# Hybrid decoder layer on eight cores: splitting the second value panel ahead of the copies and the dilated scores, and loading the first output panel into the keys' slot

## The chip, the cores and the metric

The kernel runs on one Trainium2 chip with eight cores. Each core computes its own 64 of the 512 tokens (and the keys and values of all tokens ahead of them), and no core talks to another. The time is device time in microseconds of the slowest core. The time before is the median of three timed runs. A profile comes from one further execution, in which the hardware profiler also records the cores.

## The reference, cut to what matters

```python
hn = _rmsnorm(h, g_pre_mix)
proj = hn @ w_in                                  # 1024 -> 3346 columns
o_nsa = _nsa(q, kc, vc, ks, vs, kw, vw, gates)    # compressed, selected and window attention
o_dil = _dilated(dq, dk, dv)                      # three groups with steps 1, 4 and 16
o_hg  = _hgrn2(hq, hf, hi, hg)                    # gated linear recurrence
h = h + _rmsnorm(concat([o_nsa, o_dil, o_hg]) @ w_out, g_post_mix)
u = square(relu(_rmsnorm(h, g_pre_mlp) @ w_up))   # 1024 -> 4096
h = h + _rmsnorm(u @ w_down, g_post_mlp)          # 4096 -> 1024
gate = sigmoid(_rmsnorm(h, g_ple) @ w_ple_gate)
h = h + (p @ w_ple_proj) * gate
```

All of it is in float32, with 512 tokens and one layer.

## The kernel before

**Weights come as panels.** All weights are cut into 59 panels of 1 MB (128 partitions x 2048 float32), numbered in the order of their use. Names for the numbers: `P_K` (9) holds keys, `P_C0` and `P_C1` (10 to 13) the compression, `P_DK` (14) and `P_D0` (15) dilated keys and values, `P_VA` (16) and `P_VB` (17) the two value panels, `P_OUT` (18 to 21) the output projection, then `P_PLE` (22), 16 panels up (23 to 38), 16 down (39 to 54) and 4 gate panels (55 to 58). The hardware moves them in the order in which SyncE issues them (function `load`), on one queue, one behind the other.

**Slots.** There are 9 ring slots, and 13 more places that come free in the course of the kernel. A panel in `FIRST_IN` goes into the extra place of the same position, and waits for the semaphore that stands for that place in `FREED`; the others go into the ring slot that was used longest ago, and wait until the panel that was there has been read. A panel of the tuple `SPLIT` has been read when `lo_done` has counted it, any other one when `w_used` has. SyncE issues strictly in order, so a load that waits holds back every later load. Before the change `P_OUT` goes into the first extra place (free at `hgo_mm`), and `P_OUT + 1` into ring slot 7, which held `P_K`. Ring slot 6 holds `P_VB`, and panel 27 (an up panel) is loaded there next; panels 28 and 29 wait for `vk_mm` 1.

**Splitting.** A projection in `SPLIT` runs on TensorE as three matmuls of float32r halves (`three`): high by high, high by low, low by high. ScalarE makes the high half of a panel (`hi`, line 394: a copy to float32r), VectorE the low one (`lo`, line 622: panel minus high half). W0 and W1 hold two panels each, so `hi(P_VB)` has to wait until TensorE has used `P_D0` (`w_used`), the panel two before it.

**Around the change.** The order on each engine is written out by hand. TensorE runs the second half of the `P_D0` job, then the first value tiles of `P_VA`, turns the near values DVT (lines 1172 and 1173, semaphore `dvt_mm`), makes the dilated scores in banks 4, 5 and 7 (lines 1179 to 1183, `s_mm` 3), waits until ScalarE has copied the turned near values into DV (`val_ev` 3, lines 541 and 542), and goes on with value tiles. The first use of the halves of `P_VB` comes after all of `P_VA`. VectorE adds the distance table to the dilated scores and takes their minimum (lines 826 and 828), and then makes `lo(P_VB)`.

**The small loads.** The distance table `tab` (1.4 MB) is loaded just behind the panel with number `FIRST_IN[0] - 1`, when `tr_mm` and `ad_done` have come, and the post-norm gains just behind `FIRST_IN[0]`.

Of the kernel before, what the change touches and what calls it, by code (L numbers as in the profile page):

```python
# [47 lines left out]
P_K, P_C0, P_C1, P_DK, P_D0, P_VA, P_VB = 9, 10, 12, 14, 15, 16, 17  # L48
P_OUT, P_PLE, P_UP0, P_UP1, P_DOWN, P_GATE = 18, 22, 23, 31, 39, 55
# [12 lines left out]
WARM = 18  # L62
SLOTS, EXTRA = 9, 13

FIRST_IN = (P_OUT,) + tuple(P_OUT + SLOTS + n for n in range(1, 13))
NBUF = 2

SCORED = {2: 3, 4: 5}
# [52 lines left out]
def build(nc, first, ones_in, twos_in, xo, pt, wst, gpre, gvec, gpost, pos, w2, ctab, lmask, cst, out):  # L121
# [3 lines left out]
    with ctx:  # L125
# [133 lines left out]
        for n in range(N_PANELS):  # L259
            if n <= P_KCV:  # L260
# [3 lines left out]
                continue  # L264
            s = SLOTS + FIRST_IN.index(n) if n in FIRST_IN else free.pop(0)
            free.append(s)
# [7 lines left out]
        def w_hi(n, a, b):  # L274
            return W0[:, SPLIT.index(n) % NBUF, a:b]

        def w_lo(n, a, b):
            return W1[:, SPLIT.index(n) % NBUF, a:b]
# [28 lines left out]
        def _(sp):  # L307
# [28 lines left out]
            for n in (P_HQ, P_HG, P_GT, P_K, P_Q, P_Q + 1, P_Q + 2, *range(P_C0, N_PANELS)):  # L336
                if n == FIRST_IN[3]:

# [3 lines left out]
                if n == P_GT:  # L342
# [5 lines left out]
                    sp.dma_start(ptr, pt).then_inc(S["ptr_in"], 16)  # L348
                if n == FIRST_IN[0] - 1:

                    sp.wait_ge(S["tr_mm"], 2)
                    sp.wait_ge(S["ad_done"], 1)
                    sp.dma_start(tab, ctab).then_inc(S["tab_in"], 16)
                if n == FIRST_IN[0]:

# [21 lines left out]
        def _(act):  # L377
# [7 lines left out]
            def hi(n):  # L385

                s = slot_of[n]
                act.wait_ge(raw_in[s], fill_of[n])
                k = SPLIT.index(n)
                if k == NBUF:  # L390
                    act.wait_ge(S["dual_mm"], 1)
                else:
                    act.wait_ge(S["w_used"], SPLIT[k - NBUF] + 1)
                nc.scalar.activation(w_hi(n, 0, PAN), ring[s], ACT.Copy).then_inc(S["hi_done"], 1)  # L394
# [127 lines left out]
            def turned(u):  # L522
                act.wait_ge(S["t_mm"], u + 1)
                nc.scalar.activation(PT[:, u, :, :], bank[6][:, :].rearrange("p (j n) -> p j n", j=TT),
                                     ACT.Copy).then_inc(S["t_ev"], 1)
# [11 lines left out]
            hi(P_VA)  # L537
            act.wait_ge(S["cs_arg"], 1)
            nc.scalar.activation(PC, PC, ACT.Exp, scale=-1.0).then_inc(S["cs_exp"], 1)
            act.wait_ge(S["dvt_mm"], 1)  # L540
            nc.scalar.activation(DV[:, 8, :], bank[1][:, 0:P], ACT.Copy)
            nc.scalar.activation(DV[0:OWN, 9, :], bank[1][0:OWN, P:2 * P], ACT.Copy).then_inc(S["val_ev"], 1)
            hi(P_VB)
            turned(0)
            act.wait_ge(S["s_ev"], 3)
            nc.scalar.activation(SRD, SRD, ACT.Exp, bias=mneg[:, 6:7], scale=-1.0, accum_out=den[:, 6:7]).then_inc(S["p_exp"], 1)
# [62 lines left out]
        def _(dve):  # L609
# [8 lines left out]
            def lo(n):  # L618

                k = SPLIT.index(n) + 1  # L620
                dve.wait_ge(S["hi_done"], k)
                V2.tensor_tensor(w_lo(n, 0, PAN), ring[slot_of[n]], w_hi(n, 0, PAN).bitcast(fp32),  # L622
                                 ALU.subtract).then_inc(S["lo_done"], 1)

            def scaled(ready, dst, src, scale):

                dve.wait_ge(*ready)
                V2.tensor_tensor(dst, src, scale, ALU.mult).then_inc(S["row_ev"], 1)
# [191 lines left out]
            V2.tensor_tensor(pc3, pc3, cstat[:, 0:3].unsqueeze(2).broadcast_to([P, NG, NCP]), ALU.subtract).then_inc(S["cs_arg"], 1)  # L820
            scaled((S["half_done"], 5), DK0, bank[0][:, 0:NEAR], R[:, NEAR0:SEQ])
            scaled((S["w_used"], P_D0 + 1), DVT, bank[1][:, 0:NEAR], R[:, NEAR0:SEQ])

            dve.wait_ge(S["s_mm"], 3)
            for n, (b, a, w, o) in enumerate(((4, 0, SEQ, 0), (5, SEQ, SEQ, 0), (7, 2 * SEQ, NEAR, 288))):
                link(V2.tensor_tensor_reduce(out=SRD[:, a:a + w], in0=tab[:, TB_D + a:TB_D + a + w], in1=bank[b][:, o:o + w],
                                             scale=1.0, scalar=3e38, op0=ALU.add, op1=ALU.min, accum_out=dmin[:, n:n + 1]))
            V2.tensor_reduce(mneg[:, 6:7], dmin, AX.X, ALU.min).then_inc(S["s_ev"], 1)
            lo(P_VB)
            dve.wait_ge(S["cs_exp"], 1)  # L830
            link(V2.tensor_reduce(cstat[:, 3:6], pc3, AX.X, ALU.add))
            link(V2.tensor_scalar(cstat[:, 3:6], cstat[:, 3:6], 1e-30, None, ALU.max))
# [653 lines left out]
```

## Time and profile before

| what | value |
| --- | --- |
| timed runs | 223.27 us median (222.41, 223.27, 223.43) |
| profiled execution, its own time | 221.23 us |
| its slowest core, first to last instruction | 219.4 us (cores 217.7 to 219.4) |
| TensorE busy on that core | 212.8 us (97%) |
| VectorE, ScalarE busy | 87.4 us, 81.0 us |
| DMA | 66.35 MB, mean 302 GB/s |
| chain that ended last | TensorE 81%, DMA 16% |

The profiled execution has 1.8 us outside the span of its slowest core, and is 2.0 us shorter than the median of the timed runs. TensorE is busy nearly throughout, and the 16 DMA engines too, except in two stretches in the middle. The chain that ended last is followed back from the last instruction, so it shows for one core which resource its end hung on.

### The profile page before, as it was taken

Reading aid. Unit: us, or ns where it says so; the run is one execution under the profiler, and the core shown is the slowest. Engines: PE = TensorE matmul, PEld = TensorE weight load, DVE = VectorE, ACT = ScalarE, POOL = GpSimd, SP = SyncE. Lnnn points to the kernel's source line nnn. Section 1 sums busy time; section 2 is a strip of 40 time slices with the busy share of each in tenths; the row PEclk is TensorE's granted clock in tenths of the full one; section 3 lists DMA queues with packets and bytes.
Section 4 is the critical chain, followed back from the end, with each engine's and each line's share of the span. In section 5 each row is a group of like instructions: output and inputs, shape, how many; then the busy total and the mean of one; then the engine's idle time right before and its main releaser. Section 6 shows DMA issues by size and latency. Waiting matters only on the chain.

```text
span 219.4 us, 3697 instructions; the slowest of 8 cores (217.7 to 219.4 us)
## 1 busy us (share of the span) xinstructions
PE 212.8 (97%) x1581; PEld 140.9 (64%) x1581; DVE 87.4 (40%) x183; ACT 81.0 (37%) x132; POOL 1.1 (1%) x10
## 2 busy tenths in 40 slices
PE   8899999999999999999999989999999999999994
PEld 8687779986977677796776868353333333333783
DVE  1389479996797241481953130040010010000422
ACT  4399589764320573334424340311011020000151
POOL 2000000000000000000000000000000000000000
PEclk9999999999999999999999999999999999999998
DMA  6999999999998599999099999999999999999971
GB/s 130 286 342 322 300 307 334 345 340 339 348 336 296 163 254 317 345 348 369 39 258 304 302 349 330 358 329 335 348 354 345 342 339 307 314 293 369 340 268 48
DMA packets 13184, 66.35 MB, mean 302 GB/s; under 512 B 1648, under 2 KB 2800, under 8 KB 7408
## 3 DMA queue, kind: packets, MB, share of 16 engines
q1 hardware_dynamic: 13024, 66.11, 91.1%
q8 instruction: 12, 0.20, 0.5%
q14 instruction: 4, 0.03, 0.1%
q10 hardware_dynamic: 144, 0.00, 0.0%
HBM read 65.85 MB, written 0.26 MB: 301 GB/s over the span
## 4 chain that ended last, share of the span: by engine, by line
PE 81%; DMA 16%; DVE 1%; ACT 1%; issue 1%; SPq 0%
PE bank L903 13%; PE bank L1329 13%; DMA arena<-wst 12%; PE bank L905 12%; PE bank L904 12%; PE bank L1226 9%; PE bank L935 4%; PE bank L1039 3%; DMA arena<-ones_in 3%; PE bank L1087 1%; PE bank L1113 1%; PE bank L1103 1%; PE bank L1378 1%; PE bank L948 1%; PE bank L1275 1%; PE bank L1018 1%
## 5 line engine op out<-in xcount | busy, mean ns | idle before, releaser
L903 PE MATMUL bank<-Xhi,W 128*128 128x512 f32 (+1 forms) x80 | 30.6, 383 | 1.0 <-DVE W L634 1.0
L1226 PE MATMUL bank<-arena 128*64 128x512 f32 x136 | 30.6, 595 | 0.8 <-issue 0.8
L905 PE MATMUL bank<-Xhi,W 128*128 128x512 f32 (+1 forms) x80 | 29.4, 367 | 0.0
L904 PE MATMUL bank<-Xlo,W 128*128 128x512 f32 (+1 forms) x80 | 29.3, 367 | 0.0
L903 PE MATMUL bank<-W,Xhi 128*128 128x256 f32 (+1 forms) x64 | 23.0, 359 | 0.0
L905 PE MATMUL bank<-W,Xlo 128*128 128x256 f32 (+1 forms) x64 | 21.6, 338 | 0.0
L904 PE MATMUL bank<-W,Xhi 128*128 128x256 f32 (+1 forms) x64 | 21.5, 336 | 0.0
L1226 PEld LDWEIGHTS bank<-arena 128*64 128x64 f32 x136 | 9.4, 137 | 17.9 <-issue 17.4
L903 PEld LDWEIGHTS bank<-Xhi,W 128*128 128x128 f32 x80 | 15.1, 188 | 5.5 <-issue 1.4
L859 DVE TENSOR_TENSOR arena<-bank,arena 128x256 f32<-128x256 f32 x2 | 0.8, 425 | 41.3 <-ACT arena L573 41.3
L905 PEld LDWEIGHTS bank<-Xhi,W 128*128 128x128 f32 x80 | 15.1, 189 | 2.6
L904 PEld LDWEIGHTS bank<-Xlo,W 128*128 128x128 f32 x80 | 15.1, 189 | 2.5 <-issue 0.2
L1329 PE MATMUL bank<-arena 128*64 128x512 f32 x64 | 14.7, 598 | 0.0
L1329 PE MATMUL bank<-late,arena 128*64 128x512 f32 x64 | 14.2, 592 | 0.0
L622 DVE TENSOR_TENSOR W<-arena,W 128x2048 fp32r<-128x2048 f32 x6 | 13.7, 2283 | 0.1
L903 PEld LDWEIGHTS bank<-W,Xhi 128*128 128x128 f32 x64 | 12.2, 190 | 1.9 <-issue 1.1
L905 PEld LDWEIGHTS bank<-W,Xlo 128*128 128x128 f32 x64 | 12.1, 190 | 1.4
L394 ACT ACTIVATE W<-arena 128x2048 fp32r<-128x2048 f32 x6 | 11.5, 1909 | 3.9 <-PE bank L905 3.4
L904 PEld LDWEIGHTS bank<-W,Xhi 128*128 128x128 f32 x64 | 12.2, 191 | 0.8
L573 ACT ACTIVATE arena<-bank 128x512 f32<-128x512 f32 x2 | 1.2, 597 | 26.4 <-PE bank L1226 26.4
L1329 PEld LDWEIGHTS bank<-late,arena 128*64 128x64 f32 x64 | 4.6, 137 | 9.1 <-issue 9.1
L880 DVE TENSOR_SCALAR arena<-bank,arena 128x512 f32<-128x512 f32 x2 | 1.5, 751 | 20.5 <-PE bank L1329 20.5
(223 smaller groups left out, 291.4 us busy)
## 6 DMA issues: line engine op xcount, KB each, us to landing
arena<-wst SPq DMA_DIRECT2D x42, 1024.0 KB, 19.4
late<-wst SPq DMA_DIRECT2D x14, 1024.0 KB, 20.4
arena<-twos_in SPq DMA_DIRECT2D x2, 1024.0 KB, 13.2
arena<-ones_in SPq DMA_DIRECT2D x3, 512.0 KB, 8.8
arena<-ctab SPq DMA_DIRECT2D x1, 1424.0 KB, 9.8
arena<-first SPq DMA_DIRECT2D x2, 256.0 KB, 3.1
arena<-gpost SPq DMA_DIRECT2D x2, 256.0 KB, 8.4
arena<-xo SPq DMA_DIRECT2D x1, 256.0 KB, 12.5
```

Source lines behind the costliest of these rows:

```text
L394: nc.scalar.activation(w_hi(n, 0, PAN), ring[s], ACT.Copy).then_inc(S["hi_done"], 1)
L622: V2.tensor_tensor(w_lo(n, 0, PAN), ring[slot_of[n]], w_hi(n, 0, PAN).bitcast(fp32), ALU.subtract).then_inc(S["lo_done"], 1)
L903: mm(dst, a[0], b[0], start=start, stop=False)
L904: mm(dst, a[0], b[1], start=False, stop=False)
L905: return mm(dst, a[1], b[0], start=False, stop=stop)
L935: ins = mm(dst[r, 0:w], X2[:, k, :], ring[slot_of[n]][:, k * w:(k + 1) * w], start=(k < 2), stop=(k >= KT - 2))
L948: ins = mm(dst[:, n * OWN:(n + 1) * OWN], src[:, n * P:(n + 1) * P], scale, start=True, stop=True)
L1018: ins = mm(bank[4 + lev // 4][r, o:o + HGC], KD7[r, c], QD7[r, c], start=True, stop=True)
L1039: ins = mm(bank[2 + b][o:o + 2 * NC, 0:HID], CT[b][:, m, :, :].rearrange("p k n -> p (k n)"), ring[slot_of[n + m // 8]][:, (m % 8) * HID:( ...
L1087: mm(bank[4][r, :], QT[r, g, :], T[r, 0, :], start=True, stop=True)
L1226: ins = mm(dst[half * OWN:(half + 1) * OWN, :], x, cols_of(n, o, o + 512), start=start, stop=stop)
L1329: ins = mm(bank[up_banks[h][b]][half * OWN:(half + 1) * OWN, :], XL[:, k, :], cols_of(n, c, c + 512), start=(i == 0), stop=(i == KT - 1))
```

## The change

Three edits. On ScalarE `hi(P_VB)` moves ahead of the wait for `dvt_mm` and the two copies into DV. On VectorE `lo(P_VB)` moves ahead of the wait for the dilated scores. In `FIRST_IN` the first entry becomes `P_OUT + 1`: now `P_OUT` goes into ring slot 7 (free when `P_K` has been split), and `P_OUT + 1` into the extra place that is free at `hgo_mm`. Since the table and the gains are placed by `FIRST_IN[0]`, the table is now issued behind `P_OUT` instead of ahead of it, and the gains behind `P_OUT + 1`. Panels 40 and 41 swap their slots in the same way as 18 and 19.

```diff
-FIRST_IN = (P_OUT,) + tuple(P_OUT + SLOTS + n for n in range(1, 13))
+FIRST_IN = (P_OUT + 1,) + tuple(P_OUT + SLOTS + n for n in range(1, 13))
...
             nc.scalar.activation(PC, PC, ACT.Exp, scale=-1.0).then_inc(S["cs_exp"], 1)
+            hi(P_VB)
             act.wait_ge(S["dvt_mm"], 1)
             nc.scalar.activation(DV[:, 8, :], bank[1][:, 0:P], ACT.Copy)
             nc.scalar.activation(DV[0:OWN, 9, :], bank[1][0:OWN, P:2 * P], ACT.Copy).then_inc(S["val_ev"], 1)
-            hi(P_VB)
             turned(0)
...
             scaled((S["w_used"], P_D0 + 1), DVT, bank[1][:, 0:NEAR], R[:, NEAR0:SEQ])
+            lo(P_VB)
 
             dve.wait_ge(S["s_mm"], 3)
...
             V2.tensor_reduce(mneg[:, 6:7], dmin, AX.X, ALU.min).then_inc(S["s_ev"], 1)
-            lo(P_VB)
             dve.wait_ge(S["cs_exp"], 1)
```

VectorE before, from the scaling of the near values (line 628) to the compressed softmax (line 831); line 622 is `lo(P_VB)`, the rows marked ISA are the table additions with a minimum:

```order
84 L628 TENSOR_TENSOR arena<-bank,arena 128x192 x2
85 L826 ISA arena<-arena,bank 128x512
...
89 L826 ISA arena<-arena,bank 128x192
90 L826 ISA arena 128x1
91 L828 TENSOR_REDUCE arena<-arena 128x1
92 L622 TENSOR_TENSOR W<-arena,W 128x2048
93 L831 TENSOR_REDUCE arena<-arena 128x3
```

The same place of VectorE after (lines 826 and 828 are now 827 and 829):

```order
84 L628 TENSOR_TENSOR arena<-bank,arena 128x192 x2
85 L622 TENSOR_TENSOR W<-arena,W 128x2048
86 L827 ISA arena<-arena,bank 128x512
...
90 L827 ISA arena<-arena,bank 128x192
91 L827 ISA arena 128x1
92 L829 TENSOR_REDUCE arena<-arena 128x1
93 L831 TENSOR_REDUCE arena<-arena 128x3
```

The subtraction over the whole panel moved ahead of seven instructions of the dilated scores. On ScalarE at the same place, as a difference (line 539 is the exponential of the compressed scores, 541 and 542 are the copies into DV, 524 is the copy of the first turned probabilities):

```order
 L539 ACTIVATE arena<-arena 128x96
-L541 ACTIVATE arena<-bank 128x128
-L542 ACTIVATE arena<-bank 64x128
 L394 ACTIVATE W<-arena 128x2048
+L542 ACTIVATE arena<-bank 128x128
+L543 ACTIVATE arena<-bank 64x128
 L524 ACTIVATE arena<-bank 128x512
```

The copy of the panel (line 394) moved ahead of two small copies. On SyncE's queue, as a difference (arena<-wst are panels, ctab is the table):

```order
-L323 DMA arena<-wst 128x2048 x12
+L323 DMA arena<-wst 128x2048 x13
 L353 DMA arena<-ctab 128x2848
 L323 DMA arena<-wst 128x2048
 L357 DMA arena<-gpost 128x512 x2
-L323 DMA arena<-wst 128x2048 x9
+L323 DMA arena<-wst 128x2048 x8
```

One panel more is issued ahead of the table, and one less behind the gains.

## Rows read from the trace of the kernel before

**Rows 1.** The page: its first line, and bandwidth in 40 equal slices of the span

```profile
span 219.4 us, 3697 instructions; the slowest of 8 cores (217.7 to 219.4 us)
...
GB/s 130 286 342 322 300 307 334 345 340 339 348 336 296 163 254 317 345 348 369 39 258 304 302 349 330 358 329 335 348 354 345 342 339 307 314 293 369 340 268 48
```

**Rows 2.** Cores: us from the first to the last instruction, mean granted TensorE clock

```profile
core 0: 219.3 us, clock 1.000
...
core 3: 218.2 us, clock 0.993
```

**Rows 3.** Chain that ended last, core 2: start us, us, what

```profile
186.64 27.41 DMA arena<-wst
```

**Rows 4.** Timeline of TensorE, core 0, gate panels: start us, us, instructions [idle before]

```profile
210.86 2.85 PE L1378 MATMUL bank<-late,arena 128*64 128x128 f32 x48
214.26 1.97 PE L1378 MATMUL bank<-arena 128*64 128x128 f32 x32 [0.55 <-DMA arena<-wst]
```

**Rows 5.** The same of core 5

```profile
210.38 2.85 PE L1378 MATMUL bank<-late,arena 128*64 128x128 f32 x48
213.03 1.95 PE L1378 MATMUL bank<-arena 128*64 128x128 f32 x32
```

**Rows 6.** The same of core 2

```profile
210.39 3.57 PE L1378 MATMUL bank<-late,arena 128*64 128x128 f32 x48
214.09 2.33 PE L1378 MATMUL bank<-arena 128*64 128x128 f32 x32
```

**Rows 7.** Windows, core 2: window, length, busy of PE PEld DVE ACT POOL, PEclk, DMA share, GB/s

```profile
107.00:108.00 1.00, 1.00 (x8) 0.87 (x7) 0.97 (x3) 0.01 (x1) 0.00 (x0) 1.00 0.00 0
...
110.00:111.00 1.00, 1.00 (x10) 0.54 (x4) 0.49 (x1) 0.00 (x0) 0.00 (x0) 1.00 0.84 287
...
137.00:209.00 72.00, 71.94 (x455) 28.36 (x451) 7.25 (x21) 8.40 (x19) 0.00 (x0) 1.00 1.00 336
...
212.00:213.00 1.00, 1.00 (x20) 1.00 (x18) 0.30 (x2) 0.88 (x4) 0.00 (x0) 0.81 0.56 221
```

**Rows 8.** Timeline of SyncE's queue, core 2: panel 17, the table, panels 18 and 27

```profile
53.32 0.33 SPq L323 DMA_DIRECT2D arena<-wst  x1
...
63.28 0.33 SPq L353 DMA_DIRECT2D arena<-ctab  x1
71.98 0.33 SPq L323 DMA_DIRECT2D arena<-wst  x1
...
107.80 0.33 SPq L323 DMA_DIRECT2D arena<-wst  x1
```

**Rows 9.** The page's DMA issues: count, KB each, median us from issue to landing

```profile
arena<-wst SPq DMA_DIRECT2D x42, 1024.0 KB, 19.4
...
arena<-ctab SPq DMA_DIRECT2D x1, 1424.0 KB, 9.8
```

**Rows 10.** Timeline of VectorE, core 2: first use of the table, near values, dilated scores, panel

```profile
87.16 0.69 DVE L790 CUSTOM_DVE_ANT_0 arena<-arena,bank 128x512 f32<-128x512 f32 x1 [0.23 <-PE bank L1088]
...
99.90 0.36 DVE L628 TENSOR_TENSOR arena<-bank,arena 128x192 f32<-128x192 f32 x1 [1.53 <-PE bank L905]
103.56 0.69 DVE L826 CUSTOM_DVE_ANT_0 arena<-arena,bank 128x512 f32<-128x512 f32 x1 [3.31 <-PE bank L1183]
...
105.49 2.28 DVE L622 TENSOR_TENSOR W<-arena,W 128x2048 fp32r<-128x2048 f32 x1
```

**Rows 11.** Timeline of ScalarE, core 2: first copy into DV, high half of panel 17

```profile
101.52 0.28 ACT L541 ACTIVATE arena<-bank 128x128 f32<-128x128 f32 x1 [3.10 <-PE bank L1173]
...
101.85 1.90 ACT L394 ACTIVATE W<-arena 128x2048 fp32r<-128x2048 f32 x1
```

**Rows 12.** Timeline of TensorE, core 2: value tiles behind val_ev 3; turn behind vk_mm 1

```profile
103.45 0.50 PE L903 MATMUL bank<-W,Xhi 128*128 128x512 f32 x1
...
107.44 0.60 PE L1103 MATMUL bank<-arena 128*128 128x128 f32 x4
```

**Rows 13.** Windows as in rows 7, the same stretch on core 0 and then on core 1

```profile
209.00:211.00 2.00, 2.00 (x44) 2.00 (x40) 0.28 (x1) 0.72 (x2) 0.00 (x0) 1.00 1.00 367
...
209.00:211.00 2.00, 2.00 (x43) 2.00 (x41) 0.16 (x1) 0.95 (x4) 0.00 (x0) 1.00 0.39 115
```

## The prediction, made before the changed kernel was timed

> **What bounds the kernel now.** I read the page first. The span of the slowest core is 219.4 us, and the bandwidth is above 290 GB/s in nearly all of the 40 slices, with a dip at slice 14 (163) and a hole at slice 20 (39) [rows 1]. TensorE has no such hole. So two streams run side by side, TensorE's work and the loading of panels, and the question is which of them a core ends on. The chain of waits of core 2 tells it for that core: its last link before the last gate panel's matmuls is one DMA, issued at 186.64 and landed 27.41 us later [rows 3]. A landing that late behind its issue says that the panel stood in a queue, so what matters is when the whole stream started its last unbroken stretch, and not this one issue.
>
> Then I compared the cores, because the chain of one core can mislead. On core 5 the last gate panel's matmuls follow the others without a gap: the 48 before them start at 210.38, the last 32 at 213.03, that is 2.65 us later [rows 5]. On core 0 the 48 start at 210.86 and the last 32 only at 214.26, with 0.55 us marked idle for a panel [rows 4]. On core 2 it is 210.39 and 214.09 [rows 6]. So cores 0 and 2 end on the DMA stream, and core 5 on TensorE. Cores 0 and 2 have the longest spans, 219.3 and 219.4; the next, core 3, has 218.2 [rows 1, 2].
>
> How far do they wait? By core 5's spacing of 2.65, core 0 could start its last 32 at 210.86 + 2.65 = 213.51, 0.75 us earlier than it did; core 2 at 213.04, 1.05 us earlier, or a little less, since its clock fell to 0.81 of full speed in that stretch [rows 7]. That is all that a faster stream can give in this execution, whatever its size: behind it stands TensorE, which has no other wait for a panel in the second half.
>
> The stream itself: from 137 to 209 the DMA engines are busy throughout, at 336 GB/s [rows 7], and a panel lands 19.4 us (median) after its issue [rows 9], so some six panels (1.05 MB at 336 GB/s is 3.1 us each) are queued at any time. The stream is last empty around 107 us (share 0.00 in 107:108) and runs again in 110:111 [rows 7]. What ended that hole is panel 27, issued at 107.80 [rows 8], just when VectorE's pass over panel 17 ended (105.49 + 2.28 = 107.77) [rows 10]. Everything behind 27 is served without a break. So the hole is worth its length to the stream's end, and the release of slot 6 decides it.
>
> **The change part by part.**
>
> *`hi(P_VB)` ahead of the copies into DV.* Same instruction, 1.90 us [rows 11]. It needs `w_used` of `P_D0`, the same event that VectorE's scaling of the near values waits for, and that starts at 99.90 [rows 10]. So it runs from 99.9 to 101.8. ScalarE was idle there for 3.10 us until the copies at 101.52 [rows 11]. The copies (0.43 us from 101.52 to the start of the panel at 101.85, less 0.1) now start at 101.8 instead of 101.5 and end near 102.3. Who waits for them is TensorE, whose value tiles behind `val_ev` 3 start at 103.45 [rows 12]: 1.1 us of room. Cost: zero; bounds 0 and +0.1.
>
> *`lo(P_VB)` ahead of the dilated scores.* Same instruction, 2.28 us [rows 10]. Its high half is ready at 101.8, so it runs from 101.8 to 104.1, and slot 6 is free 3.7 us earlier (107.8 - 104.1). VectorE sat idle for 3.31 us until the scores came at 103.56 [rows 10]; 2.9 of that are used now (99.90 + 0.36 + the wait, up to 103.56), and the pass sticks out by 104.1 - 103.56 = 0.55 us. Queued behind it on VectorE are the seven instructions of the dilated scores, then the compressed softmax and the scaling of the dilated probabilities. The scores are 0.55 late; ScalarE's exponential over them too; but the softmax behind is then about 1.7 early, since the 2.28 us no longer stand ahead of it. TensorE asks for these scores to be read only when it writes the next ones, behind the turn at 107.44 [rows 12], while they would be read by about 106.1. Cost: zero; bounds 0 and +0.1. Without the cover of that room it would be 0.55.
>
> *What the release triggers.* Panel 27 is issued at 104.1 instead of 107.80. It found the engines empty and they ran again within 2.3 us (110:111 is 0.84 busy), so the stream restarts at about 106.4 and serves 27 in 3.4 us, till 109.8. Panel 28 waits for `vk_mm` 1, which comes at 107.44, where the turn behind it starts [rows 12]; plus 2.3 it can be served at 109.8, just in time. Before, it was held back by 27. From there on the queue holds several panels, so the whole stream up to the end is earlier by 3.7 us at most; I take 3.5, between 3.7 and, if a small hole opens behind 27, 3.0. The last panel would land at 214.05 - 3.5 = 210.5, while TensorE wants it at 213.04 or later. The wait is gone with 2.5 us to spare, and what is late next is TensorE itself.
>
> *`P_OUT` into slot 7, ahead of the table.* Slot 7's keys are split long before, so the load is issued right behind panel 17's (53.32), instead of at 71.98 [rows 8]. SyncE waited there for the table's turn (63.28) anyway, so nothing on the queue is held. It fills the first hole (slice 14). But the stream has nothing to do with that time: panel 26 is then through up to a panel's 3.1 us sooner, and the engines stay empty until 27 is issued. Worth to the end: 0, with or without the other edit. It costs the table one panel of queue, 3.1 us: it landed 9.8 us after 63.28, at 73.1 [rows 8, 9], now at 76.2, and its first reader starts at 87.16 [rows 10]. Panel 19 takes the place at 71.98, and TensorE uses 19 only after 18, over 50 us later. Cost: zero, 11 us of room.
>
> *Sum.* In the profiled execution: stream -3.5 us at its end, of which the slowest cores can use 0.75 (core 0, 219.3 to 218.55) and up to 1.05 (core 2, 219.4 to about 218.4). The slowest is then core 0 at 218.55, just above core 3 at 218.2. That is 219.4 - 218.55 = 0.85 us off the span and off 221.23, giving 220.4.
>
> The timed runs are 2.0 us longer than the profiled one (223.27 against 221.23), and no row says in what. If that is outside, or is TensorE's, the gain stays 0.85. If part of it is waiting for panels, the gain is larger, up to the 3.5 of the stream. It cannot be smaller by that reason. I round up to 1.0: 223.27 - 1.0 = 222.3 us.
>
> Where the stream of a core ends depends on its neighbour as well. In 209:211 core 0 still loads at a share of 1.00, while core 1 has only 0.39 left [rows 13]: of the two, core 0 was served later by over 2 us. The Trainium skill, page "HBM Reference", section "Specifications (TRN2)", says that two cores share the bandwidth of one domain and that each gets about half when both stream. The trace agrees that two cores end apart and that one of them speeds up when the other is done (core 0 moves 367 GB/s in that stretch, core 2 336 on average before [rows 7, 13]), but not that the halves are equal. With equal halves the ends of cores 0 and 1 would meet about 1 us earlier than core 0's, and there would be no wait to remove.
>
> **The rivals.**
>
> *The stream is the bound in the timed runs by more than in this one.* For it: the timed runs are longer by 2.0 us, and cores end their loading over 2 us apart, which an execution could deal out worse. Against it: core 5 shows no wait for a panel at all here [rows 5]. The gain is then 0.85 plus the further waiting, 0.85 + 2.0 = 2.9 us: 220.4 us; at most 3.5: 219.8.
>
> *No wait to remove.* In an execution whose pairs share evenly, both cores of a pair end loading with TensorE ahead of neither; then the change moves only idle time of the queue, and the time stays at 223.3. The page named above is the rule that would give this. The rows of this execution speak against it for cores 0 and 2.
>
> *The clock falls earlier, and the kernel gets slower.* On core 2 TensorE's granted clock is 0.81 in 212:213, at the very end [rows 7], and 32 gate matmuls take 2.33 us there instead of 1.95 [rows 5, 6], 0.2 us more for each us of work. The rest of the kernel ran at 1.00, the 2.4 GHz level. If the loading, which now runs without the holes, brings that fall forward, each us by which it comes earlier costs 0.2. From 4 to 5 us earlier it takes back the gain of 0.85; slower by 1.1 us needs some 10 us. At 15 us earlier: 0.85 - 3.0, that is +2.1, 225.4 us. For it: nothing but that it happened once on one die; against it: from 137 to 209 the engines were as busy as they will be, at 1.00.
>
> *The change doesn't do what it says*, if `hi(P_VB)` cannot start at 99.9 because its panel is not there. It was issued at 53.32 [rows 8], 46 us before; I give it no chance of its own.
>
> **How the numbers follow.** A measurement of this kernel can tell about 0.5% (1.1 us) from no change, that is 222.15 on the fast side. The forecast (small wait removed, 0.85 to 1.3 us, 222.0 to 222.4) has a chance of 0.50, and three tenths of it lie beyond that bound. The larger wait has 0.33, all of it faster. No wait to remove has 0.10, the clock 0.07. So faster is 0.15 + 0.33 = 0.48, same 0.35 + 0.10 = 0.45, slower 0.07. The range takes in the larger wait down to 220.2 and no gain with the spread of the three timed runs, 223.5; what it leaves out is the slower rival and the end of the larger wait.
>
> **What the profile of the changed kernel would show.** Step by step: line 394's last instance at 99.9 and line 622's at 101.8; panel 27 issued at about 104.1; no hole near slice 14, and a hole between about 102 and 106.5 instead of 105 to 110; loading over at about 209 instead of 212.5; gate matmuls on cores 0 and 2 with no idle time for a panel; spans within 217.7 to 218.6. TensorE's start times from 99 to 209 should be the same to 0.1 us: a wait at 103.5 would mean that the copies into DV are late. The prediction is wrong if some cores still wait for the last panel, or if TensorE loses time anywhere ahead of it.

## The result and the profile after

| | before | changed |
| --- | --- | --- |
| timed runs, median | 222.91 us (222.41 to 223.43, 6 runs) | 220.58 us (220.26 to 221.47, 6 runs) |
| ratio, 95% interval | | 0.990 (0.9876 to 0.9925) |
| profiled execution, its own time | 221.23 us | 220.26 us |
| its cores, first to last instruction | 217.7 to 219.4 us | 217.5 to 218.5 us |

The change gains 2.3 us, 1.0%. Of the forecast, 222.3 us, the direction and the range (220.2 to 223.5) held; its size did not. The two profiled executions differ by 1.0 us only, close to the 0.85 that the prediction worked out for them; the timed runs gain more, and that has to be explained. All medians from here on are of executions in which every core ran near full clock.

The page of the changed kernel, its first line and the bandwidth of 40 slices (core 3, the slowest):

```profile
span 218.5 us, 3697 instructions; the slowest of 8 cores (217.5 to 218.5 us)
...
GB/s 150 283 325 324 294 304 325 309 357 327 324 328 328 343 313 335 333 304 271 163 219 281 319 350 320 334 331 340 331 339 343 336 324 322 337 344 320 331 232 48
```

Slice 14, at 163 before, has 343, and slice 20, at 39 before, has 163 [rows 1]: the first hole of the stream is gone, the second one is shorter. (The page of before is that of core 2, its slowest.) To compare instants I take core 2 of both. Windows of core 2 of the changed kernel (columns as in rows 7):

```profile
72.00:73.00 1.00, 1.00 (x12) 0.70 (x10) 0.99 (x3) 1.00 (x1) 0.00 (x0) 1.00 1.07 321
...
103.00:104.00 1.00, 1.00 (x7) 0.74 (x6) 1.00 (x2) 0.00 (x0) 0.00 (x0) 1.00 0.23 98
104.00:105.00 1.00, 1.00 (x8) 0.89 (x7) 0.96 (x3) 0.48 (x1) 0.00 (x0) 1.00 0.57 115
...
106.00:107.00 1.00, 1.00 (x6) 0.84 (x5) 0.72 (x4) 1.00 (x1) 0.00 (x0) 1.00 0.97 410
...
108.00:109.00 1.00, 1.00 (x6) 0.55 (x4) 0.29 (x1) 0.32 (x1) 0.00 (x0) 1.00 0.37 37
...
137.00:208.00 71.00, 70.94 (x431) 27.39 (x427) 6.78 (x21) 8.24 (x18) 0.00 (x0) 1.00 1.00 333
...
210.00:211.00 1.00, 1.00 (x26) 1.00 (x23) 0.16 (x1) 0.72 (x2) 0.00 (x0) 1.00 0.00 0
```

Before, the engines moved nothing at 107:108 and still loaded weights at 212:213 [rows 7]. Now the hole is short on core 2: the least busy window is 103:104, a dip at 108:109 follows (panel 28 comes only just in time), and on this core the loading is over before 210. The rate in between is no higher, 333 against 336 GB/s. So the stream was not made faster, but started earlier.

Core 2 alone makes the shift look larger than it is, since it is the late core of its pair before and the early one after. Cores 2 and 3, what is still moved from 205 on, before and then after:

```profile
205.00:216.00 11.00, 10.69 (x170) 9.93 (x171) 4.58 (x16) 3.93 (x11) 0.00 (x0) 0.93 0.73 253
205.00:216.00 11.00, 10.08 (x169) 9.68 (x168) 5.00 (x18) 3.98 (x10) 0.00 (x0) 0.93 0.54 180
...
205.00:216.00 11.00, 9.61 (x169) 9.21 (x168) 5.07 (x18) 3.98 (x10) 0.00 (x0) 1.00 0.41 138
205.00:216.00 11.00, 10.41 (x176) 9.92 (x174) 4.61 (x17) 4.67 (x12) 0.00 (x0) 1.00 0.62 215
```

Core 2 has less left, core 3 more. The mean over the eight cores falls from 2.29 to 1.92 MB, which at 336 GB/s is 1.1 us and not the 3 us of core 2. Part of the reason is that the two executions do not load equally fast even where the kernels are still the same, as a table further down shows.

The timelines of core 2 of the changed kernel, at the place of the change: VectorE, ScalarE, SyncE's issue of panel 27, TensorE.

```profile
99.54 0.36 DVE L628 TENSOR_TENSOR arena<-bank,arena 128x192 f32<-128x192 f32 x1 [1.54 <-PE bank L905]
101.55 2.29 DVE L622 TENSOR_TENSOR W<-arena,W 128x2048 fp32r<-128x2048 f32 x1 [1.65 <-ACT W L394]
103.76 0.68 DVE L827 CUSTOM_DVE_ANT_0 arena<-arena,bank 128x512 f32<-128x512 f32 x1
```

```profile
99.60 1.92 ACT L394 ACTIVATE W<-arena 128x2048 fp32r<-128x2048 f32 x1 [1.54 <-PE bank L905]
101.42 0.25 ACT L542 ACTIVATE arena<-bank 128x128 f32<-128x128 f32 x1
101.57 0.26 ACT L543 ACTIVATE arena<-bank 64x128 f32<-64x128 f32 x1
```

```profile
103.87 0.33 SPq L323 DMA_DIRECT2D arena<-wst  x1
```

```profile
103.09 0.50 PE L903 MATMUL bank<-W,Xhi 128*128 128x512 f32 x1
```

This execution's core 2 reaches the place 0.36 us earlier than before's (99.54 against 99.90 [rows 10]). Apart from that it is as written down: the high half starts with the release of `P_D0`, the low half follows at once, the dilated scores start 0.6 us after TensorE has them (102.66 + 0.50), and panel 27 is issued at 103.87 instead of 107.80 [rows 8]. The copies into DV end at 101.83, 1.26 us ahead of the value tiles that need them.

The end, gate panels on TensorE, of cores 0, 2 and 3 of the changed kernel, in that order:

```profile
210.26 2.85 PE L1378 MATMUL bank<-late,arena 128*64 128x128 f32 x48
212.91 1.95 PE L1378 MATMUL bank<-arena 128*64 128x128 f32 x32
```

```profile
210.05 2.85 PE L1378 MATMUL bank<-late,arena 128*64 128x128 f32 x48
212.70 1.95 PE L1378 MATMUL bank<-arena 128*64 128x128 f32 x32
```

```profile
210.85 2.85 PE L1378 MATMUL bank<-late,arena 128*64 128x128 f32 x48
213.50 1.95 PE L1378 MATMUL bank<-arena 128*64 128x128 f32 x32
```

All have core 5's spacing of 2.65 us [rows 5] now, and none waits for a panel, where cores 0 and 2 did [rows 4, 6]. Core 3 is 0.8 us behind core 2 here, and it is that much behind already at 25 us: the matmul of line 978 starts at 24.9 there and at 24.1 on core 2.

**What the timed runs say.** The runs of before in the table above have no spans on record, but all the others have. The time is the slowest span plus 1.73 to 1.87 us in each of them, of both kernels, so whatever makes the timed runs of before longer than its profiled one is inside the spans. Three runs of each kernel from one series, spans of cores 0 to 7:

```
before  222.66: 218.3 220.7 217.5 219.6 220.2 218.3 220.8 219.1
before  222.52: 219.7 217.6 220.7 218.8 219.6 217.5 219.4 218.0
before  223.59: 220.1 218.7 219.5 217.9 221.8 218.1 219.9 217.9
changed 220.39: 218.3 218.1 218.2 218.6 218.3 218.3 217.4 217.9
changed 220.31: 218.2 217.9 217.7 218.0 218.0 218.5 218.3 217.3
changed 220.62: 218.0 218.0 217.8 217.9 218.8 217.9 218.1 217.9
```

Before, of each two neighbours (0 and 1, 2 and 3, and so on) one ends between 217.5 and 219.1 in these three runs and the other some 2 us later, and which one changes from run to run. (In other runs of before some pairs end together, as 220.2 and 220.0.) The mean difference within a pair is 1.77 us in the nine runs of before of that series and 0.37 in the six of the changed kernel. The fastest core hardly moves (mean 217.6 and 217.4), the slowest falls from 220.9 to 218.7. Of each pair the core that ends first gains 0.5 us (218.4 to 217.9), the one that ends second 1.9 (220.2 to 218.2): most of the gain lies in the cores that came second.

### The profile page after: what moved, and what is told of

It is laid out like the page before. It is cut to its first block, busy times and chain, and to the rows that moved or that the text cites. A ratio compares the mean times of both kernels' runs of the same rounds, so it can differ in the third digit from the quotient of the medians.

```text
span 218.5 us, 3697 instructions; the slowest of 8 cores (217.5 to 218.5 us)
## 1 busy us (share of the span) xinstructions
PE 212.7 (97%) x1581; PEld 141.2 (65%) x1581; DVE 87.8 (40%) x183; ACT 81.2 (37%) x132; POOL 1.1 (1%) x10
## 4 chain that ended last, share of the span: by engine, by line
PE 89%; DMA 6%; ACT 1%; SPq 1%; DVE 1%; issue 1%
PE bank L1226 17%; PE bank L1329 13%; PE bank L903 12%; PE bank L905 11%; PE bank L904 11%; DMA arena<-twos_in 6%; PE bank L935 4%; PE bank L1378 3%; PE bank L1039 3%; PE bank L1275 2%; PE bank L1087 1%; PE bank L1113 1%; PE bank L1103 1%; PE bank L948 1%; PE bank L1018 1%; PE bank L1343 1%
## 5 line engine op out<-in xcount | busy, mean ns | idle before, releaser
L622 DVE TENSOR_TENSOR W<-arena,W 128x2048 fp32r<-128x2048 f32 x6 | 13.8, 2293 | 1.8 <-ACT W L394 1.6
## 6 DMA issues: line engine op xcount, KB each, us to landing
arena<-ctab SPq DMA_DIRECT2D x1, 1424.0 KB, 13.8
```

## The experiments

The kernels of one series ran on the same chip, with the kernel before among them, and each ratio is to that one. Each series had another chip: the kernel before took 220.8 us in the first series and 222.7 and 222.6 in the other two that could be used. In one more series all cores ran at granted clocks of 0.90 to 0.96; three of its four kernels were repeated and are told here by the repeat, and the fourth (panel 27 held until about 110.5 us) gives no verdict. Where a chip lay lower, the numbers expected in us are to be read through the ratio.

Both half changes, the short hold of panel 27 and the cut in the kernel before come from the first series only, where the whole gain is 0.3%.

**One half of the change each.** Only the two moves:

```diff
-FIRST_IN = (P_OUT + 1,) + tuple(P_OUT + SLOTS + n for n in range(1, 13))
+FIRST_IN = (P_OUT,) + tuple(P_OUT + SLOTS + n for n in range(1, 13))
```

(against the changed kernel.)

> Only the two edits on ScalarE and VectorE: the high and low half of panel 17 are made early, while the first output panel stays in its old place. Theory A (the gain is the earlier release of slot 6, with panel 27 issued 3.7 us earlier): the whole gain, ratio to the kernel before 0.990, about 220.7 us, first hole of the stream still there near 72 to 74.5 us. Theory B (the output panel ahead of the table, which fills the first hole, gives the gain): 222.9 us, ratio 1.000. Theory C (both share it): about 221.8 us, 0.995.

Measured: ratio 0.9971 (0.9954 to 0.9987), 220.20 us. Only the edit of the slots, in the kernel before:

```diff
-FIRST_IN = (P_OUT,) + tuple(P_OUT + SLOTS + n for n in range(1, 13))
+FIRST_IN = (P_OUT + 1,) + tuple(P_OUT + SLOTS + n for n in range(1, 13))
```

> Only the edit of FIRST_IN: panel 18 into slot 7 ahead of the table. Theory A: nothing, 222.9 us, ratio 1.000; the first hole is filled, but the second one begins 3 us earlier and ends at the same time, near 110 us. Theory B: the whole gain, 220.7 us, 0.990. Theory C: 221.8 us.

Measured: ratio 0.9996 (0.9977 to 1.0015), 220.81 us. Windows of core 2, of the split alone and then of the slot alone:

```profile
73.00:74.00 1.00, 1.00 (x12) 0.65 (x10) 0.99 (x2) 1.00 (x1) 0.00 (x0) 1.00 0.00 0
...
104.00:105.00 1.00, 1.00 (x8) 0.87 (x7) 0.97 (x4) 0.00 (x0) 0.00 (x0) 1.00 0.74 311
...
107.00:108.00 1.00, 1.00 (x9) 0.83 (x7) 0.53 (x4) 0.70 (x2) 0.00 (x0) 1.00 0.91 311
```

```profile
73.00:74.00 1.00, 1.00 (x14) 0.63 (x10) 1.00 (x3) 1.00 (x1) 0.00 (x0) 1.00 0.54 228
...
104.00:105.00 1.00, 1.00 (x8) 0.83 (x7) 0.91 (x3) 0.25 (x1) 0.00 (x0) 1.00 0.00 0
...
109.00:110.00 1.00, 1.00 (x8) 0.55 (x11) 0.93 (x4) 0.17 (x1) 0.00 (x0) 1.00 0.00 0
```

With the slot alone the first hole is mostly filled (228 GB/s at 73:74), and what was loaded there is missing later: the engines stand empty from 104 through 110. With the split alone the first hole stays, and at 107:108 the stream runs. Where the time of before is 220.8, the split's 0.3% is all that there is to gain, as before_cut shows below. So theory A holds on which edit gains, though not on its 1.0% for this chip, and the output panel's new place does nothing to the time there. The two edits were not taken apart on a chip where the gain is 1.0%.

**The release held back.** The changed kernel with one line more on SyncE:

```diff
             def load(n):
                 s = slot_of[n]
+                if n == 27:
+                    sp.wait_ge(S["vk_mm"], 1)
```

> The changed kernel, with one wait more on SyncE: panel 27 is issued only when vk_mm has come (about 107.5 us), as late as in the kernel before, though its slot is free at 104.1. All compute engines run the changed order. Theory A: the gain is gone, 222.8 us, ratio 1.000 (0.3 us earlier than before at best). Rival (the new order on VectorE and ScalarE or the output panel is what helps): stays at 220.6 us, 0.990.

Measured: ratio 1.000 (0.9981 to 1.002), 220.71 us beside 220.81 for before. All compute engines run the changed order here; only panel 27 is late again (issued at 107.54 on core 2), and the gain is gone. The gate panels on TensorE of core 3 wait again:

```profile
210.19 2.97 PE L1380 MATMUL bank<-late,arena 128*64 128x128 f32 x48
213.66 1.97 PE L1380 MATMUL bank<-arena 128*64 128x128 f32 x32 [0.50 <-DMA arena<-wst]
```

So the new order on VectorE and ScalarE has no worth of its own that could be told here. What counts is when panel 27 is issued.

**The other way, 7 us later.** The same line with another semaphore:

```diff
+                if n == 27:
+                    sp.wait_ge(S["w_used"], P_VA + 1)
```

> The changed kernel with panel 27 held until w_used of the first value panel (about 114.8 us), 7.0 us later than in the kernel before and 10.7 later than in the changed one, at full clock if the chip grants it. Theory A: the end of the stream moves by that, all cores end on it: 7 us more than before where before itself waits for the stream (222.9 us), 5 to 6 where it hardly does (221.0): 226 to 230 us, ratio 1.024 to 1.031. Rival (slack in the queue swallows a late panel): 1.000.

Measured: 229.93 us beside 222.61, ratio 1.0314 (1.0261 to 1.0368), that is 7.0 us (5.8 to 8.2). Panel 27 is issued at 115.01 on core 2, 7.2 us later than at 107.80 in the profile of before. TensorE of core 1, from the down panels on (a DMA in brackets ended the idle time before):

```profile
196.08 1.94 PE L1228 MATMUL bank<-late,arena 128*64 128x512 f32 x8 [0.26 <-DMA late<-wst]
198.79 1.94 PE L1228 MATMUL bank<-late,arena 128*64 128x512 f32 x8 [0.77 <-DMA late<-wst]
202.00 1.94 PE L1228 MATMUL bank<-late,arena 128*64 128x512 f32 x8 [1.27 <-DMA late<-wst]
...
221.65 3.50 PE L1380 MATMUL bank<-arena 128*64 128x128 f32 x32 [2.19 <-DMA arena<-wst]
```

and the windows of core 2:

```profile
137.00:209.00 72.00, 67.18 (x384) 23.44 (x382) 4.48 (x12) 7.29 (x15) 0.00 (x0) 1.00 0.99 334
```

The late panel 27 is felt first at 195 to 201 us, depending on the core, and then at one panel after the other. The queue behind it hides the shift for 80 us but never makes it up: the DMA engines are 0.99 busy in between, so they have no idle time in which they could.

**What the wait costs in the kernel before.** The kernel before with only a quarter of each gate panel loaded (3 MB less at the stream's end, the gate projection computed in part from stale weights):

```diff
-                    sp.dma_start(ring[s][:, 0:width(n)], wst[n - P_HQ, :, 0:width(n)]).then_inc(raw_in[s], 16)
+                    m = PAN // 4 if n >= P_GATE else width(n)
+                    sp.dma_start(ring[s][:, 0:m], wst[n - P_HQ, :, 0:m]).then_inc(raw_in[s], 16)
```

(and the same for the places in two pieces.)

> The kernel before, with only a quarter of each of the four gate panels loaded (3 MB less, 9 us less of loading at 336 GB/s at the end of the stream; the gate projection then uses stale weights, so this part of the computation is left out). It measures what the wait for the last panels costs in timed runs, all else as before. Theory A (the timed runs of before wait 2 us and more for the last panels, the first rival of the prediction): 220.6 us, ratio 0.990, like the changed kernel. Theory D (as in the forecast, the wait is 0.85 us everywhere, and the rest of the gain came from elsewhere): 222.0 us, 0.996.

Measured: ratio 0.9976 (0.9961 to 0.999), 220.37 us, like split_only's 0.9971 and 220.20 us in the same series. On core 4, which was the slowest, nothing waits any more:

```profile
211.25 2.85 PE L1380 MATMUL bank<-late,arena 128*64 128x128 f32 x48
213.90 1.95 PE L1380 MATMUL bank<-arena 128*64 128x128 f32 x32
```

The size expected (0.990) was not met, since on this chip the kernel before took 220.8 us; taking the waiting out gained 0.5 us. But that is, within the intervals, what the split gains there: the gain is this wait, and nothing else shows. It also answers the rival that both edits together are worth 1.0% on any chip: with no panel to wait for, this kernel takes 220.4 us, and 1.0% below 220.8 would be 218.6.

**The size goes with the chip.** The changed kernel unaltered, beside the kernel before on another chip:

> The changed kernel as it is, once more beside the kernel before, since the series before ran at granted clocks of 0.92 to 0.96. Theory A (the gain is the wait for the last panels, and its size goes with how late the stream of before ends in an execution): the ratio depends on the time of before. Where before takes 221.0 us, 0.997; where it takes 222.9 us, 0.990; the changed kernel itself stands at 220.3 to 220.6 us either way, since TensorE sets it. Rival (a fixed gain of the program): the same ratio 0.990 wherever it runs.

Measured: 220.37 us beside 222.66, ratio 0.9896 (0.9871 to 0.9922). The changed kernel stands at 220.6 and 220.4 us in its two comparisons (its split alone at 220.2 in the first series, where the changed kernel itself was not run), and the kernel before at 220.8 or at 222.6 to 222.9. The traces show a difference between the chips where it can't come from the kernels: up to panel 17's issue at 53 us they load the same in the same order. GB/s of each profile, mean over its eight cores, and MB still moved from 205 on:

| profile | 20 to 50 us | 137 to 205 us | MB from 205 on | time of before there |
| --- | --- | --- | --- | --- |
| slot_only, hold27 | 332, 334 | 338, 336 | 2.2, 2.2 | 220.8 |
| split_only | 334 | 338 | 1.3 | 220.8 |
| before | 330 | 337 | 2.3 | not on record |
| changed | 324 | 333 | 1.9 | 222.9 |
| values_first_second | 324 | 334 | 1.8 | 222.7 |
| hold27_long_second | 323 | 334 | 3.7 | 222.6 |

The two runs with cut gate panels fit in, with 333 (before_cut) and 325 GB/s (values_first_cut) from 20 to 50 us. So where before is slow the chip loads 1 to 3% more slowly, from the start. The profile of before (221.23 us) has the loading rate of the first series, and so does its mean difference within a pair (0.8 us, 0.77 in the first series, 1.77 and 1.80 in the two others). As an estimate, the 102 us of loading behind panel 27's release take about 1 us longer at 334 than at 337 GB/s, some half of the 1.8 us that the kernel before is longer. The changed kernel ends its loading early enough to hardly feel that. No profile of the kernel before was taken on a chip of the slower kind, so how long it waits there is inferred from the times, and whether the rate belongs to the chip or to the hour is open, since each series had a chip of its own.

**A further step.** In both profiles TensorE has one more stop, 0.77 us ahead of the first output panel. Core 3 of the changed kernel, ScalarE and TensorE:

```profile
130.81 0.48 ACT L514 ACTIVATE arena<-bank,arena 128x256 f32<-128x256 f32 x1
131.39 1.08 PE L1226 MATMUL bank<-arena 128*64 128x512 f32 x4 [0.77 <-issue]
```

The view names no releaser, but the stop ends when ScalarE's copy of the first value tile (lines 513 and 514) does, which stands behind the copy of the last turned probabilities. In the changed kernel:

```diff
             turned(4)
-            turned(5)
             values(0, 1)
+            turned(5)
             values(2, 3)
```

> The changed kernel with the copy of the first value tile (lines 513 and 514) ahead of the copy of the last turned probabilities on ScalarE, at full clock. TensorE's stop of 0.77 us ahead of the first output panel ends when that copy ends. If TensorE sets the changed kernel's time: 0.77 us below it, 219.5 to 219.8 us, ratio to before lower by 0.0035. If the stream still sets it: the same as the changed kernel.

Measured: 220.19 us beside 220.37 for the changed kernel, ratio to before 0.9887 (0.9859 to 0.9915). The stop is gone, as TensorE of core 3 shows at the first output panel; at its end the old wait is back:

```profile
129.91 0.40 PE L905 MATMUL bank<-W,Xlo 128*128 128x512 f32 x1
130.23 1.94 PE L1226 MATMUL bank<-arena 128*64 128x512 f32 x8
...
209.69 2.85 PE L1378 MATMUL bank<-late,arena 128*64 128x128 f32 x48
212.99 1.97 PE L1378 MATMUL bank<-arena 128*64 128x128 f32 x32 [0.45 <-DMA arena<-wst]
```

The mean over all cores and runs fell from 218.04 to 217.33 us, 0.7 of the 0.77. The mean of the slowest core fell by only 0.3 (218.68 to 218.36), and that is what is timed: neither of the two outcomes expected, but both in part. With the ends of the loads cut as above, too:

> The changed kernel, with the first value tile copied ahead of the last turned probabilities on ScalarE, and only a quarter of each of the four gate panels loaded (that part of the weights is stale, so the gate projection is left out in part). Theory: with TensorE's stop of 0.77 us gone the stream sets the slowest core again, by 0.2 to 0.5 us of waiting for the last panel on one or two cores. With the end of the stream cut by 9 us nothing waits, and all cores end at TensorE's time: spans 217.0 to 217.6, 219.4 us, 0.8 to 1.0 below the changed kernel. Rival (what spreads the cores is the start of the kernel and not its end): spans up to 218.5 remain, 220.2 us.

Measured: 219.80 us beside 222.61, ratio 0.9866 (0.9824 to 0.9908); mean over the cores 217.21, mean of the slowest 218.05. No stop of TensorE is listed after 90 us on any core. Beside the step without the cut, measured in another series, the slowest core has 0.3 us less, and the time is 0.6 below the changed kernel's and not the 0.8 to 1.0 that were expected. The span of the slowest core stays 0.8 us above the mean, so that part is not made by the end of the loads. Part of it is made at the start, as the rival had it. Core 2 of this run and core 4 of before_cut:

```profile
11.09 0.47 PE L905 MATMUL bank<-Xhi,W 128*128 128x512 f32 x1 [1.50 <-DVE W L636]
```

```profile
11.58 0.47 PE L905 MATMUL bank<-Xhi,W 128*128 128x512 f32 x1 [1.60 <-DVE W L636]
```

TensorE waits there for the low half of an early weight block, by 0 to 1.5 us depending on the core in one profile and 0 to 1.6 in the other, and with TensorE busy nearly throughout behind it there is nothing that could make up for that. On core 2 the halves were late because ScalarE had waited 3.36 us for one of the first loads (`ones_in`). The two longest waits of this run are on cores 2 and 0 (1.10), whose spans, 217.5 and 217.8, are the longest of the eight; in before_cut core 4 is the slowest, with 218.9. The step beats the changed kernel by no more than a measurement here can tell.

## Why the prediction was right or wrong

**The path.** Right: cores 0 and 2 ended on the stream and the others on TensorE, and the last unbroken stretch of the stream is set by panel 27's issue. hold27 and hold27_long_second show it from both sides, at about 1 us of time (7.0 for 7.2) for each us where all wait.

**The two moves on VectorE and ScalarE, at no cost.** Right. Forecast: panel 27 at 104.1, the scores 0.55 us late, copies 1.1 us ahead of their reader. Measured: 103.87, 0.6 and 1.26, and from those value tiles to the first output panel TensorE takes 27.49 us on core 2 in both (103.45 to 130.94, 103.09 to 130.58). hold27, with all of it in and panel 27 late, bounds the cost at 0.2%. (The 0.43 us that the prediction gives for the copies is 0.33 by the two starts that it names; nothing hangs on it.)

**The output panel ahead of the table, worth 0.** Right in time where it was measured, and in why: the hole moved and did not close. The table landed 13.8 us after its issue on core 3 and 15.5 on core 2, 4 to 6 us more than the 9.8 of before [rows 9], where 3.1 were forecast for one panel. It lands at 78.5 (62.97 + 15.5) at the latest, 8 us ahead of its reader instead of 11; that is still free.

**The stream earlier by 3.5 us.** Too high. Panel 27 was issued 3.9 us earlier, but the end of the stream moved less. In the first series, with equal loading rates, 2.2 MB are left from 205 on with panel 27 late (hold27, slot_only) and 1.3 MB with it early (split_only): 0.9 MB, or 2.7 us, from one execution each. Between the profiles before and after it is 1.1 us in the mean, since the second one loads more slowly. On core 2 it looks like 3 us, and core 3 ends its loading later than before. Since the slowest core waited only some 1 us, this did not touch the 0.85.

**The size of the wait.** Wrong. This is the term that failed: "0.85, rounded up to 1.0", measured 2.3, and again 2.3 on the second chip of that kind. The 0.85 was about right for an execution like the profiled one: 1.0 us between the two profiles, and 0.6 us in the first series, whose chip loads as fast. The fault was to carry it over to the timed runs, though these were 2.0 us longer than the profiled one. The prediction held it open whether the 2.0 us lay outside, in TensorE or in waiting. Outside is 1.8 us in all executions whose spans are on record. TensorE is no slower where before is slow, since the changed kernel takes 220.4 to 220.6 us there. What differs is the loading, 1 to 3% slower from the start, and an earlier stream takes 2.3 us off; that these 2.3 us were waiting for panels follows from this, but no profile of before shows them. The condition of the first rival, with 0.33, is what happened. Its 220.4 us against 220.58 is closer than its term deserves: it took the whole 2.0 us as waiting, a gain of 2.9 where 2.3 were measured, and the time before itself came out 0.36 us lower with three more runs (222.91 for 223.27). The forecast case, with 0.50, was 1.7 us off.

**The neighbour.** The prediction read the later end of core 0 as a share of the bandwidth that was smaller than core 1's. The Trainium skill, page "HBM Reference", section "Specifications (TRN2)", says that with both cores of a domain streaming each gets about half of its bandwidth, 358 GB/s. From 137 us on the profile of before agrees that the shares are equal, at a somewhat lower rate. Cores 0 and 1, before:

```profile
107.00:110.00 3.00, 3.00 (x19) 2.26 (x21) 2.83 (x8) 1.07 (x3) 0.00 (x0) 1.00 0.00 0
137.00:209.00 72.00, 71.94 (x454) 28.34 (x454) 6.97 (x21) 8.40 (x19) 0.00 (x0) 1.00 0.99 337
...
107.00:110.00 3.00, 3.00 (x20) 1.61 (x18) 2.31 (x8) 0.60 (x1) 0.00 (x0) 1.00 0.50 131
137.00:209.00 72.00, 71.94 (x448) 28.38 (x446) 7.25 (x21) 8.71 (x19) 0.00 (x0) 1.00 1.00 338
```

The rates are equal, 337 and 338 GB/s, but core 1 loads again by 110 us and core 0 does not. Over all cores of that profile, loading restarts at about 108.0 on five of them and at 109.5 to 110.5 on cores 5, 2 and 0, and these are the three that end it last. They are also the three whose TensorE stood still longest near 10 us (0.95, 1.00 and 1.54 us, the others up to 0.55), so that slot 6 comes free up to 1 us later there (108.23 on core 0, 107.45 on core 1). So in this profile the gap at the end is laid at the start and at the restart; why a restart takes up to 2.3 us on these cores and under 1 us on the others, no run shows. The gap was the usual thing on the slower chips: 1.77 us in the mean over nine timed runs, and 0.77 over 31 in the first series. The rival built on the rule, no wait to remove, did not happen: equal rates did not bring equal ends.

**The clock.** The rival did not happen: the mean granted clock is 0.998 to 1.000 on all cores of the profile after, and 1.00 from 205 to 216 us on cores 2 and 3, which had fallen to 0.81 at 212 before. With the holes smaller it did not fall earlier.

## What to carry to other kernels

When two streams, loading and matmuls, end within 1% of each other, a hole in the earlier half of the loading is paid at the end, as far as the loading then ends last, however deep the queue in between. Ask of each hole which release ends it, and move that release; a load that was moved forward from behind the hole filled another hole here and brought nothing. Read the end of a stream on all cores and not on one, since which core is late changes from run to run. And before a gain is carried from one profiled execution to the timed runs, ask where these are longer, and compare the loading rate of the profiles in a stretch that the change does not touch: with 2 to 3% less of it the gain was 2.3 us instead of 0.6.

## What was not expected

Which core of a pair ends second changes from run to run, while the mean gap stays wide in the kernel before (1.77 and 1.80 us in two series, 0.77 on the faster chip) and shrinks to 0.37 once the stream is early enough that it no longer sets the end. And a late panel shows itself 80 us after the place where it was late, on other panels than its own; in the profile of the kernel before TensorE is busy throughout at that place.
